# A two-layer hybrid encoder trunk: one convolution, one pair of gate products and their sigmoids placed later in three engines' queues

### Which function is being tuned?

```
def rg_lru(x, w_a, b_a, w_x, b_x, lam):              # x: the convolved a_x, 3 tiles of 128 channels
    r = sigmoid(x_blocks @ w_a + b_a)                 # "gates": two products for each tile
    i = sigmoid(x_blocks @ w_x + b_x)
    a = exp(-RG_C * r * softplus(-lam))
    return linear_scan(a, sqrt(1 - a*a) * (i * x))

def hybrid_mixer(x, ...):
    a_x, a_gate, q, k, v, f_logit, c_u = split(x @ w_in)
    xa    = causal_depthwise_conv(a_x, conv_w, conv_b)     # 4 taps
    out_a = gelu(a_gate) * rg_lru(xa, ...)
    out_b = forgetting_attention(q, k, v, log_sigmoid(f_logit + b))
    out_c = s5_ssm(c_u, ...)          # complex scan, output products, gelu, then y * sigmoid(y @ w_glu)
    return concat(rms(out_a), rms(out_b), rms(out_c)) @ w_out
```

### What does the change do?

On VectorE, the three taps of tile 0's convolution are queued behind the S5 chain. On TensorE, `gates(0)` is queued behind `s5_outputs`, and `gates(1)` behind the first two score products. On ScalarE, the sigmoids (and tanh) of tile 0 are queued behind the two GELUs. The same holds in both layers; no operation is added or removed.

```
@@ ScalarE
                 query_out(10, 0)
-                gate_sigmoids(0)
                 key_out(11, 0)
                 ahead_mix(6)
                 ahead_mix(7)
                 s5_gelu()
                 A.activation(gg[:, 0, :], gg[:, 0, :], ACT.Gelu_apprx_tanh).then_inc(gate_gelu, 1)
+                gate_sigmoids(0)
                 gate_sigmoids(1)
                 attn_exp(0)
@@ VectorE
                 forget_series()
-                conv(0)
                 ahead_mix(3)
                 s5_turn_back()
                 s5_scans()
                 s5_turn_on()
+                conv(0)
                 conv(1)
@@ TensorE
                 z_event(10)
-                gates(0)
                 z_event(11)
                 s5_outputs()
-                gates(1)
+                gates(0)
                 scores(0)
                 scores(1)
+                gates(1)
                 z_event(12)
```

### What did one profiled run look like?

How to read it: one execution, slowest core, us unless ns; L and a number is a source line. 1 busy time by engine, 2 the same in 40 slices (tenths; PEclk the granted TensorE clock), 3 DMA queues, 4 the chain that set the end, 5 groups by cost and what they waited for, 6 DMA issues and landing times.

```text
span 988.1 us, 13826 instructions
## 1 busy us (share of the span) xinstructions
PE 967.2 (98%) x5606; PEld 849.3 (86%) x5606; DVE 671.4 (68%) x808; ACT 528.2 (53%) x648; POOL 246.6 (25%) x370
## 2 busy tenths in 40 slices
PE   7999999999999999999999999999999999999997
PEld 6888888889988888888888888888999888888885
DVE  4686665686887655555777775567597876565656
ACT  4554544637973454545546444554689445454551
POOL 3019995010331000000010599910012310000000
PEclk9999999999999999999999999999999999999998
DMA  8856554464245656565495555544722475556541
GB/s 271 270 181 204 175 182 157 148 199 127 103 146 184 222 175 202 180 197 186 145 276 200 178 196 188 171 170 124 219 108 86 137 247 190 194 183 201 176 164 43
DMA packets 140143, 175.47 MB, mean 178 GB/s; under 512 B 11216, under 2 KB 124464, under 8 KB 140080
## 3 DMA queue, kind: packets, MB, share of 16 engines
q1 hardware_dynamic: 138352, 168.30, 53.3%
q0 software_dynamic: 1728, 6.29, 1.8%
HBM read 173.51 MB, written 1.05 MB: 177 GB/s over the span
## 4 chain that ended last, share of the span: by engine, by line
PE 83%; DVE 8%; ACT 4%; SPq 2%; issue 1%; DMA 1%; POOL 1%; DVEq 0%; POOLq 0%
PE bank L1648 29%; PE bank L1651 15%; PE bank L1619 11%; PE bank L1620 11%; PE bank L1621 11%; SPq L423 2%; PE bank L1624 1%; DVE xn L1323 1%; DVE xn L1329 1%; ACT whi L682 1%; DVE xtok L1295 1%; DVE bn L1314 1%; DVE wlo L1076 1%; PE bank L1774 1%; PE bank L1968 1%
## 5 line engine op out<-in xcount | busy, mean ns | idle before, releaser
L1076 DVE TENSOR_TENSOR wlo<-raw,whi 128x2048 fp32r<-128x2048 f32 (+1 forms) x157 | 363.9, 2326 | 113.5 <-ACT whi L682 112.7
L1648 PE MATMUL bank<-xT,whi 128*128 128x512 f32 x1280 | 320.1, 392 | 0.2 <-DVE act_lo L1121 0.2
L682 ACT ACTIVATE whi<-raw 128x2048 fp32r<-128x2048 f32 (+1 forms) x157 | 297.2, 1897 | 13.2 <-DMA raw<-in_ffn_w_down 5.9
L1648 PEld LDWEIGHTS bank<-xT,whi 128*128 128x128 f32 x1280 | 232.2, 189 | 43.5 <-DVE act_lo L1121 0.4
L1651 PEld LDWEIGHTS bank<-xT,wlo 128*128 128x128 f32 x1280 | 174.6, 190 | 12.5
L1651 PE MATMUL bank<-xT,wlo 128*128 128x256 f32 x1280 | 178.5, 282 | 0.0
L1619 PE MATMUL bank<-whi,act_hi 128*128 128x512 f32 x376 | 148.7, 395 | 0.0
L1620 PE MATMUL bank<-wlo,act_hi 128*128 128x512 f32 x376 | 146.8, 390 | 0.0
L1621 PE MATMUL bank<-whi,act_lo 128*128 128x512 f32 x376 | 146.6, 390 | 0.0
L730 ACT ACTIVATE gs<-bank 128x512 f32<-128x512 f32 x40 | 23.9, 598 | 164.4 <-PE bank L1651 164.3
L1115 DVE TENSOR_TENSOR gs<-bank,gs 128x512 f32<-128x512 f32 x40 | 27.6, 691 | 101.0 <-ACT gs L730 100.8
(11 more groups left out here) (316 smaller groups left out, 1232.5 us busy)
## 6 DMA issues: line engine op xcount, KB each, us to landing
raw<-in_ffn_w_up SPq DMA_DIRECT2D x44, 1024.0 KB, 5.3
raw<-in_ffn_w_down SPq DMA_DIRECT2D x44, 1024.0 KB, 4.9
raw<-in_ffn_w_gate SPq DMA_DIRECT2D x43, 1024.0 KB, 5.3
raw<-in_w_in SPq DMA_DIRECT2D x8, 1024.0 KB, 5.5
raw<-in_w_out SPq DMA_DIRECT2D x8, 1024.0 KB, 5.2
raw<-in_w_in SPq DMA_DIRECT2D x12, 512.0 KB, 5.3
raw<-in_w_in SPq DMA_DIRECT2D x4, 780.0 KB, 4.3
lngb<-in_ln_g POOLq DMA_DIRECT2D x6, 512.0 KB, 3.9
```

Of the source, the lines that this page charges most:

```text
L682: A.activation(body(whi, n), body(raw, n), ACT.Copy).then_inc(hi_done, 1)
L1076: V.tensor_tensor(body(wlo, n), body(raw, n), body(whi, n).bitcast(F32), ALU.subtract).then_inc(lo_done, 1)
L1648: T.matmul(bank[bnk + ft][:, :], hi[:, k, c], xT[:, k, :, :].rearrange("p a n -> p (a n)"), start=k == 0, stop=False)
```

### How fast was the old version?

| | |
|---|---|
| median of 3 runs | 991.29 us (989.66 to 991.5) |
| the profiled execution | 989.84 us, its span 988.1 us |
| TensorE busy | 967.2 us, 98% of the span |
| VectorE, ScalarE busy | 671.4 us (68%), 528.2 us (53%) |
| mean granted clock of TensorE | 0.997 |
| share of TensorE in the chain that ended last | 83% |

### Did it help?

The kernel now needs 0.68% more time.

The changed kernel took 997.51 us (median of 6, 996.19 to 999.28) against 991.27 us (median of 6, 989.4 to 992.06): a ratio of 1.0068, 95% interval 1.0057 to 1.008, or 6.2 us by the medians (the ratio isn't the quotient of the two medians; it puts the loss at 6.7 us). The profiled execution took 998.27 us with a span of 996.5 us. The mean granted clock of TensorE is 0.994 to 0.996 in the six executions; in fourteen executions of the kernel before, taken beside the experiments, it is 0.996 to 0.999. VectorE and ScalarE do what they did, 671.7 and 525.7 us (ScalarE has two table loads fewer); TensorE is busy for 969.7 us.

The account below looks back on a forecast made before the run. The prediction took TensorE, 98% busy, to bound the kernel. It added 2.2 us for layer 0 and 1.5 us for layer 1 to 991.3 us, giving 995.0 us, between 992.8 and 996.4.

Parts of the forecast that it names:

- both layers' sums: Mixers of both layers: a net loss of 2.2 us counted for layer 0 and 1.5 us for layer 1.
- TensorE's wait of 0.5 us for S5's last step goes, in both layers.: TensorE in each mixer: the S5 chain starts about 1.4 us earlier, so its wait goes, gaining 0.5 us per layer.
- Layer 0's GELU stays: ScalarE, layer 0: GELU stays at 252.0 us, as the split ahead of it waits for a transfer of w_out.
- Layer 1's GELU: ScalarE, layer 1: GELU waited 0.24 us for S5's outputs and can start at 735.3 to 736.0 us.
- The second tile's gate products wait for the first tile's sigmoids: TensorE, shared gate bank: second tile's products wait for sigmoids now behind GELU, the later ending at 255.07 us in layer 0.
- Then come the second gate products, 0.9 to 1.1 us: TensorE behind the sigmoids: after these products the projection resumes 2.5 us late in layer 0, 1.2 to 1.9 in layer 1.
- ScalarE falls behind by 1.9 us, less than TensorE.: ScalarE, layer 0: about 1.9 us behind, so some 0.3 us may come back where TensorE later waits for it.
- TensorE has no idle time behind this to win it back.: TensorE behind layer 1's late projection: no idle time in which to win back the 1.2 to 1.9 us.
- The way in which the kernel could have come out not slower: Mixers: much earlier GELU, second gates hardly wait, both S5 waits saved, 990.3 us; faster 4%, within 0.2% 11%.

### Why was the prediction wrong?

It forecast slower by 3.7 us (995.0 us, 992.8 to 996.4) and the kernel became slower by 6.2 us by the medians, 0.68% or 6.7 us by the ratio (997.51 us). The direction and TensorE's new wait were right; what the wait does to the products behind it was left out of both layers' sums. Below, "before" is the kernel before the change, and times within a layer are counted from S5's input products, which lie ahead of everything that the change moves.

- **TensorE's wait of 0.5 us for S5's last step goes, in both layers.** It did: TensorE's list of waits has it no more. By itself it brought nothing in layer 0. With tile 0's convolution put back ahead of the S5 chain, layer 0 cost 2.0 us more than before, against 2.1 us where S5 ended early and useless products, put into TensorE's new wait, kept the clock up (one trace each).
- **Layer 0's GELU stays, because ScalarE's split of a weight piece ahead of it waits for a transfer of w_out.** It held within 0.3 us: GELU started after 23.8 us instead of 23.5, with ScalarE waiting 1.62 us for that transfer. Layer 1's GELU started after 22.8 us instead of 23.1, inside the forecast, and the split ahead of it now waits for w_out too, for 0.69 us.
- **The second tile's gate products wait for the first tile's sigmoids, as both tiles use one PSUM bank.** They did, for 3.07 and 2.14 us. Where the second tile got a bank of its own and didn't wait, the kernel took 992.62 us, 0.19% above the kernel before instead of 0.68%: this wait, with what it brings behind it, is the main cause.
- **"Then come the second gate products, 0.9 to 1.1 us", and the projection at its usual pace.** This is the step that failed. The two terms were taken from rows with the granted clock at 1.00; behind the idle TensorE the clock was at 0.50 for some 3 us in each layer. The gate products took 2.04 and 1.67 us, and the first projection products behind them mostly 0.41 us instead of 0.28. So layer 0 cost 3.8 us where 2.2 were counted, and layer 1 3.3 where 1.5 were. With ten useless products put into the two waits the clock stayed at 1.00. Then the first projection product came 2.5 us late in layer 0, as forecast, and 1.9 us late in layer 1, the upper end of the forecast. The layers cost 2.1 and 2.0 us, and the kernel was 0.38% slower than before: 3.8 us, near the sum that was forecast (3.3 us by the medians). The clock is the other 3 us.
- **ScalarE falls behind by 1.9 us, less than TensorE.** It fell behind by 3.4 us in layer 0, as its second tile's sigmoids waited 1.83 us for the slow gate products. With the second bank it was 1.3 us behind. TensorE then waited 2.8 us for ScalarE's copies of the keys, against 0.3 before, and the kernel was 1.9 us slower than before; that these waits are all of the 1.9 us was argued from the trace and not tried.
- **TensorE has no idle time behind this to win it back.** It held: from the attention branch's square sums in layer 0, behind all that the change moves, to layer 1's S5 input products both kernels took 417.5 us, and from the same square sums in layer 1 to the end both took 208 us.

The main cause of the measured 6.2 us, then: moving the first tile's sigmoids behind GELU makes TensorE stand still 5.2 us in all for a PSUM bank, and behind each of the two stops its clock was at half for some 3 us. The way in which the kernel could have come out not slower, a GELU that starts much earlier, was shut by the transfer of w_out.

### What carries over to other kernels?

Cost a new stop of a saturated TensorE as its length and, where the clock falls, the slow products behind it: here stops of 3.07 and 2.14 us brought some 1.5 us more each. Before starting a producer earlier, look for what else its consumer waits for; here ScalarE, which runs GELU, stood waiting for a transfer of weights however early S5's outputs were. And where an operation that frees a buffer is queued later, the next user of that buffer moves with it, on whichever engine it runs; a second buffer took back 4.8 us of 6.7.

### What did the runs show of the hardware that had not been expected?

- Behind 3.07 us and 2.14 us without products, in a kernel in which TensorE is otherwise 97% busy, the granted clock was 0.50 for some 3 us.
- With the first convolution back ahead of S5, it fell to 0.50 behind a wait of only 1.35 us, followed by S5's narrow products of 64 columns, and was down for some 10 us; in the other layer of the same execution, the same wait of 1.36 us and the same products left it at 1.00. What tells these two apart was not tried.
- The length of a stop alone doesn't decide it. In the first half-step of layer 0, which no run touches, TensorE waited 2.00 us in the changed kernel, and the next eight records took 3.66 us, with the clock at 0.50 from 36 to 38 us. In the kernel with the useless products it waited 2.61 us at the same place, and they took 2.11 us with the clock at 1.00:

```profile
34.74 3.66 PE L1648 MATMUL bank<-xT,whi 128*128 128x512 f32 x8 [2.00 <-DVE act_lo L1121]
...
34.76 2.11 PE L1648 MATMUL bank<-xT,whi 128*128 128x512 f32 x8 [2.61 <-DVE act_lo L1121]
```

- Ten useless products in the two waits for the bank made the changed kernel about 3 us faster.
